# Two-layer hybrid encoder trunk on eight cores: exponentials of the decays in SBUF, and another order of TensorE's work in the output stage

**Profile.** How to read it: one execution, slowest core, us unless ns; L and a number is a source line. 1 busy time by engine, 2 the same in 40 slices (tenths; PEclk the granted TensorE clock), 3 DMA queues, 4 the chain that set the end, 5 groups by cost and what they waited for, 6 DMA issues and landing times.

```text
span 2224.1 us, 51141 instructions; the slowest of 8 cores (2201.6 to 2224.1 us)
## 1 busy us (share of the span) xinstructions
PE 1971.3 (89%) x16372; PEld 1095.9 (49%) x16372; DVE 1344.0 (60%) x2090; ACT 1500.1 (67%) x2266; POOL 926.7 (42%) x915
## 2 busy tenths in 40 slices
PE   2998999989988999599879989998998889985998
PEld 0455666545555565244434456664455555652443
DVE  2674454536789256688836644544567881666885
ACT  1568999746688567567633499996557875774663
POOL 2793110145412165377836711101453122644774
PEclk9999999989999999599999999999999999996999
DMA  9115000010654676596650050001007547755874
GB/s 188 49 39 79 11 9 11 11 30 4 129 166 138 130 171 173 163 266 224 201 119 1 1 82 11 9 11 37 1 7 155 160 132 135 185 150 174 265 258 152
DMA packets 199591, 235.75 MB, mean 106 GB/s; under 512 B 43036, under 2 KB 152604, under 8 KB 197288
## 3 DMA queue, kind: packets, MB, share of 16 engines
q1 hardware_dynamic: 148808, 199.84, 28.7%
q0 software_dynamic: 50528, 32.64, 11.5%
HBM read 185.65 MB, written 75.76 MB: 118 GB/s over the span
## 4 chain that ended last, share of the span: by engine, by line
PE 66%; DVE 9%; issue 8%; ACT 8%; DMA 7%; POOL 1%; DVEq 0%; ACTq 0%; SPq 0%; POOLq 0%; another core or an unknown queue 0%; PEldq 0%; PEld 0%
PE psall L528 17%; PE psall L828 11%; PE psall L1511 7%; PE psall L811 7%; PE psall L1892 5%; DMA arena<-w_in 4%; PE psall L1537 3%; PE psall L1022 2%; DVE arena L2016 2%; ACT arena L869 2%; ACT arena L1112 2%; PE psall L996 2%; DMA arena<-na_tab 2%; PE psall L1556 2%; PE psall L1530 2%
## 5 line engine op out<-in xcount | busy, mean ns | idle before, releaser
L528 PE MATMUL psall<-arena 128*128 128x512 bf16 x2048 | 472.0, 390 | 57.9 <-DMA arena<-w_in 37.0
L869 ACT ACTIVATE arena<-psall 128x1024 bf16<-128x1024 f32 x512 | 476.9, 1052 | 16.2 <-PE psall L811 15.0
L528 PEld LDWEIGHTS psall<-arena 128*128 128x128 bf16 x2048 | 200.6, 100 | 301.7 <-issue 85.9
L828 PE MATMUL psall<-arena 128*128 128x129 bf16 x4096 | 333.5, 223 | 10.1 <-DVE arena L900 5.5
L828 PEld LDWEIGHTS psall<-arena 128*128 128x128 bf16 x4096 | 236.4, 98 | 136.7 <-issue 132.2
L1892 PE MATMUL psall<-arena 128*128 128x512 bf16 x1024 | 244.8, 384 | 25.7 <-DVE arena L1984 22.9
L1140 DVE TENSOR_TENSOR arena<-arena 128x640 bf16<-128x640 f32 (+1 forms) x256 | 198.7, 811 | 34.9 <-ACT arena L1112 31.7
L811 PE MATMUL psall<-arena 64*128 64x512 bf16 x1024 | 201.6, 386 | 12.8 <-ACT arena L869 9.6
L879 POOL TENSOR_SCALAR arena<-arena 128x4 f32<-128x4 f32 x32 | 15.7, 489 | 449.4 <-DVE arena L918 449.4
L727 POOL TENSOR_TENSOR arena<-arena 128x16 f32<-128x16 f32 x64 | 191.5, 2992 | 10.1 <-POOL arena L724 1.1
L1462 POOL TENSOR_TENSOR arena<-arena 128x512 bf16<-128x512 f32 x128 | 134.1, 1076 | 128.3 <-ACT arena L1628 97.1
(11 more groups left out here) (197 smaller groups left out, 3536.3 us busy)
## 6 DMA issues: line engine op xcount, KB each, us to landing
arena<-x SPq DMA_DIRECT2D x48, 512.0 KB, 5.9
arena<-na_tab SPq DMA_DIRECT2D x16, 1344.0 KB, 8.4
arena<-w_in POOLq DMA_DIRECT2D x20, 1024.0 KB, 20.7
sz_d<-arena SPq DMA_DIRECT2D x64, 256.0 KB, 2.6
xs_d<-arena SPq DMA_DIRECT2D x64, 256.0 KB, 3.3
arena<-xs_d SPq DMA_DIRECT2D x32, 512.0 KB, 4.7
arena<-s_d SPq DMA_DIRECT2D x64, 256.0 KB, 5.2
arena<-sz_d SPq DMA_DIRECT2D x32, 512.0 KB, 6.1
```

The lines of the kernel that those rows point to most:

```text
L528: t = e.matmul(out, c.hdnT[:, k, tt * 128:(tt + 1) * 128], w, start=(k == 0), stop=(k == 7))
L828: t = e.matmul(c.bank(4 + bk)[:, off:off + 129], D.Pt[i % 3][:, a * 128:(a + 1) * 128], D.V[:, kt, h, :], start=(kt == 0 and off == 0), st ...
L869: e.activation(out=D.Pt[i % 3], in_=c.psall[:, (i % 2) * 1024:(i % 2 + 1) * 1024], func=AF.Exp).then_inc(c.a_P, 1)
```

**Old kernel.**

| | before |
|---|---|
| time, median of 3 (range) | 2227.51 us (2226.81 to 2228.54) |
| profiled execution, its own time | 2225.63 us |
| span of its slowest core (core 5) | 2224.1 us |
| spans of the 8 cores | 2201.6 to 2224.1 us |
| busy PE / DVE / ACT / POOL | 1971.3 / 1344.0 / 1500.1 / 926.7 us |
| chain that ended last, by engine | PE 66%, DVE 9%, issue 8%, ACT 8%, DMA 7% |
| L1892 PE, the output projection's matmuls, x1024 | 244.8 us busy |
| granted clock, mean of core 5 | 0.960 |

**Task.**

```python
SEQ = 2048; D_MODEL = 1024; SSD_HEADS = 16; SSD_CHUNK = 128   # DEPTH = 2, BATCH = 8
...
def _ssd_chunked(x, a, bm, cm):
    ...
    a_cs = jnp.cumsum(a, axis=-1)
    lmat = jnp.exp(_segsum(a))                       # exponentials of the decays
    scores = jnp.einsum('bclhn,bcshn->bhcls', cm, bm) * lmat
    y_diag = jnp.einsum('bhcls,bcshp->bclhp', scores, x)
    ...
    y_off = jnp.einsum('bclhn,bchpn->bclhp', cm, entering) * state_decay_out
    return (y_diag + y_off).reshape(b, L, h, p)
...
    y = y.reshape(b, L, SSD_WIDTH) * jax.nn.silu(z.astype(jnp.float32))
    yg = y.reshape(b, L, SSD_GROUPS, SSD_WIDTH // SSD_GROUPS)
    yg = yg * lax.rsqrt(jnp.mean(yg * yg, axis=-1, keepdims=True) + EPS)
...
    for i in range(DEPTH):
        ...
        y = jnp.concatenate([y_ssd, y_diff, y_na], axis=-1)
        x = x + jnp.einsum('ble,ed->bld', y, w_out[i].astype(y.dtype))
```

**Patch.** The exponentials are written to two new SBUF tiles `S.E` (float32, one for each half of the heads) instead of back into their PSUM bank, and VectorE's multiplication reads them there. TensorE's `mo_A` now waits for the exponentials of the unit before (`m_E`) instead of for their multiplication (`m_M`); the exponentials wait for the multiplication that last read their tile. On TensorE, `mo_A(u + 2)` moves from behind the second eight matmuls of the output half to in front of them. To make room, the scratch output of one squaring on ScalarE shares memory with that of another, and two waits between them are added.

```diff
--- before.py
+++ after.py
@@ -313,7 +313,6 @@
     S.t3 = [A.alloc([128, 512], BF16) for _ in range(2)]
     S.ya = [A.alloc([128, 512], F32) for _ in range(2)]
     S.yb = A.alloc([128, 512], F32)
-    S.sqj = A.alloc([128, 512], BF16)
     S.yy = [A.alloc([128, 512], F32) for _ in range(2)]
     S.ssn = A.alloc([128, 2], F32)
     S.yo = [A.alloc([128, 512], BF16) for _ in range(2)]
@@ -321,11 +320,13 @@
     O = c.O = Ctx()
     O.nwb = A.at(md3, [128, DM], F32)
     O.sqj = A.at(md3 + DM, [128, DM], BF16)
+    S.sqj = O.sqj[:, 0:512]
     O.ss = A.alloc([128, NT], F32)
     O.hb = [A.alloc([128, DM], BF16) for _ in range(2)]
     O.yt = [A.alloc([128, 8, 256], BF16) for _ in range(2)]
     O.xt = [A.alloc([128, DM], F32) for _ in range(2)]
     O.ot = [A.alloc([128, DM], F32) for _ in range(2)]
+    S.E = [A.alloc([128, 4, 128], F32) for _ in range(2)]
     A.release(m)
 
 
@@ -1867,7 +1868,7 @@
     e.wait_ge(c.m_R[ci % 2], 4 * loads(l, ci, 2))
     for hf in range(2):
         if u >= 1:
-            e.wait_ge(c.m_M, 2 * (U - 1) + hf + 1)
+            e.wait_ge(c.m_E, 2 * (U - 1) + hf + 1)
         for d in range(2):
             r = slice(32 * (2 * g + d), 32 * (2 * g + d) + 32)
             t = e.matmul(c.bank(2 * hf + d), S.wT[r, ci, :], c.Rr[ci % 2][r, hf * 512:(hf + 1) * 512])
@@ -1939,10 +1940,10 @@
             t.then_inc(c.o_tr, 1)
         if fuse and tt == NT - 1:
             prep_proj(c, e, 2 * (l + 1), *QK_FIRST[3])
+        if u + 2 < NU:
+            mo_A(c, e, l, u + 2)
         if out_half(u):
             mo_out(c, e, l, *out_half(u), range(8, 16))
-        if u + 2 < NU:
-            mo_A(c, e, l, u + 2)
         if 2 <= u < NU + 2:
             p = u - 2
             P = l * NU + p
@@ -2013,7 +2014,7 @@
                 e.wait_ge(c.m_Y, W - 1)
             for hf in range(2):
                 e.wait_ge(c.m_E, 2 * W + hf + 1)
-                e.tensor_tensor(out=S.Mt[w % 2][:, hf * 4:(hf + 1) * 4, :], in0=c.bank(2 * hf).rearrange("p (h t) -> p h t", t=128),
+                e.tensor_tensor(out=S.Mt[w % 2][:, hf * 4:(hf + 1) * 4, :], in0=S.E[hf],
                                 in1=bc(S.G[:, w, :].unsqueeze(1), [128, 4, 128]), op=ALU.mult).then_inc(c.m_M, 1)
         tt = hdn_tile(u)
         if fuse and tt is not None:
@@ -2088,8 +2089,9 @@
 
 def mo_exp(c, e, l, w, hf):
     e.wait_ge(c.m_sel, 2 * (l * NU + w) + hf + 1)
-    bank = c.bank(2 * hf)
-    e.activation(out=bank, in_=bank, func=AF.Exp).then_inc(c.m_E, 1)
+    if w >= 1:
+        e.wait_ge(c.m_M, 2 * (l * NU + w - 1) + hf + 1)
+    e.activation(out=c.S.E[hf], in_=c.bank(2 * hf).rearrange("p (h t) -> p h t", t=128), func=AF.Exp).then_inc(c.m_E, 1)
 
 
 def mo_act(c, e, l):
@@ -2128,12 +2130,15 @@
             e.wait_ge(c.m_yz, P + 1)
             if p >= 1:
                 e.wait_ge(c.m_sq, P)
+            if fuse and hdn_tile(u) is not None:
+                e.wait_ge(c.o_sq, hdn_tile(u) + 1)
             e.activation(out=S.sqj, in_=S.yy[p % 2], func=AF.Square, accum_out=S.ssn[:, p % 2:p % 2 + 1]).then_inc(c.m_sq, 1)
         tt = hdn_tile(u + 1)
         if fuse and tt is not None:
             e.wait_ge(c.o_add, 2 * (l * NT + tt + 1))
             if tt >= 1:
                 e.wait_ge(c.o_sq, tt)
+            e.wait_ge(c.m_sq, l * NU + min(u, NU))
             e.activation(out=O.sqj, in_=O.ot[tt % 2], func=AF.Square, accum_out=O.ss[:, tt:tt + 1]).then_inc(c.o_sq, 1)
```

**Forecast.** The prediction took TensorE as pacing the second layer's output stage at 5.60 us a unit, then a new loop of 6.4 us. It summed +20 + 5 - 5 = +20 us, to 2247 us, range 2232 to 2264.

**Effect.** The kernel now needs 2.4% more time.

The changed kernel is slower: the ratio to the kernel before is 1.024 (95% interval 1.0226 to 1.0254), so about 53 us on 2227.5 (2227.5 x 0.024). The prediction was 2247 us, with a range up to 2264. The profiled execution took 2275.14 us, its slowest core (core 2) spans 2273.6 us.

What follows compares the result with a forecast made beforehand.

Steps and rivals of the forecast that it cites:

- The loop through the new order: Output stage: second eight, output add, exponentials, next unit's exponent matmuls, next second eight; 6.4 us a turn, 0.8 over 5.6.
- the place of the exponentials: Exponentials' new location, named together with extra waits on ScalarE; claimed to cost next to nothing.
- The second layer: Its output stage: about 25 units at full clock slowed from 5.6 us to the loop's 6.4 us; +20 us.
- The first layer: Its output stage: 26 units of 6.27 us, where VectorE also normalises, each lengthened by 0.15 to 0.3 us; +5 us.
- the gap of the loop: First layer: the gap in the 6.4 us loop, into which VectorE's normalising work was said to fit.
- The first units: Before unit 5, no output add, so the loop is open; earlier PSUM release takes 5 us off, both layers together.

**Why the prediction had the side right and the size wrong.**

The prediction said +20 us, to 2247 us, with a range up to 2264. Measured were about +53 us by the ratio of 1.024 (2283 us in the median).

**The main cause.** The change makes VectorE's multiplication of the exponentials by the scores read both its inputs from SBUF, beside GpSimd's addition of the two state parts (`ya` + `yb`), which reads and writes SBUF too. Two multiplications then take 2.36 us instead of 1.28 us; one of them stands until the addition is done. That is about 63 us of VectorE's busy time (150.3 us for 128 against 128 x 0.68). VectorE could not absorb it, as it was idle only 0.63 us of a unit of 5.60 us before. And it sits in a loop that sets the pace: output add, first eight projection matmuls, second bank 6 matmul, its product, two multiplications, next output add. With TensorE's old order this loop measured 6.43 us, against units of 5.5 to 5.6 us before. With the exponentials in SBUF and TensorE's old order, cutting that addition to 8 of 512 columns moved the kernel from 1.0226 to 0.9939 of the time before (64 us), while the same cut in the kernel before gave 1.0005 (0.9974 to 1.0036). Another GpSimd operation does the same: with that addition cut, a multiplication beside the gating multiplication took 1.34 us, and 0.68 us in the kernel before. The Trainium skill's page "SBUF — State Buffer", section "SBUF: two separate sides", says that VectorE and GpSimd share one pair of SBUF ports as an exclusive lock, and that a VectorE operation with two SBUF inputs blocks against a GpSimd one that reads SBUF. By that rule an input in PSUM keeps the multiplication clear, and the traces agree: 0.68 us beside the addition with one input in PSUM, 1.76 us with both in SBUF, and 0.68 us again with the addition cut.

**The loop through the new order: right.** The prediction said that the moved exponent matmuls put the next second eight behind the exponentials, and those behind the output add, in a loop of 6.4 us, above TensorE's own pace. With the addition cut to 8 columns and the new order kept, this loop stood in the trace by itself at 6.31 us per unit, and the kernel took 1.0064 of the time before; with the old order as well it took 0.9939. So the order costs 1.3% (1.0064 / 0.9939) when nothing else is slow, 20.8 us of it in the second layer's stage (187.1 against 166.3 us). In the changed kernel it hides behind the other loop, of 6.43 us: taking the order back alone moved the ratio only from 1.0240 to 1.0226, within the intervals.

**That "the place of the exponentials" costs "next to nothing": the step that failed.** The prediction gave this term nothing and no reason, and so took the multiplication at its old 0.68 us, though the diff changes where one of its inputs lies and the trace of the kernel before has GpSimd's addition of 1.27 us beside it. It was the largest term of the change, and it was missing from the sum: +1.08 us for each pair (2.36 against 1.28 us), some 64 us of the kernel's time when it acts alone, with the old order.

**The second layer: near the right size, partly by accident.** Predicted +20 us, measured +24.8. The forecast unit of 6.4 us was nearly met (6.44 and 6.65 us by turns), but the slower multiplications alone, with the old order, give the same units, and the order alone gives 6.31 us. That the two loops are so nearly equal, and so hide each other, was luck.

**The first layer: mis-sized.** The prediction gave +5 us, as VectorE's normalising work was to fit into the gap of the loop; measured +27.2. Where the addition was cut short and only the order stayed, VectorE sat idle 1.54 us of a unit without normalising work and 0.48 us of one with it, so the work took about 1.06 us of the gap. The slower multiplications take as much (1.08 us) and come in every unit. With the gap gone, a unit with normalising takes 7.6 us and one without 6.65 us at least, against 6.7 and 5.9 before. With the short addition and the new order this stage took 193.8 us, 1.4 more than before and 7.2 more than with the old order (186.5), near the +5 of the prediction, so the reasoning on the gap itself was sound. Some 4.5 us of the +27.2 are TensorE's clock: behind the first units, four units of core 5 ran partly at its lower level against one before, for about 1.5 us each.

**The first units: right in kind, and only without the conflict.** The prediction took off 5 us for both layers, since the PSUM banks come free earlier. The first five units took 26.7 us before in either layer. In the changed kernel they took 27.6 us in the first layer and 26.6 us in the second, so it gained nothing there. With the addition cut, in either order, they took 22.8 and 22.2 us: the earlier release is worth 3.9 and 4.5 us, more than the 5 us in sum that were predicted, and the slow multiplications ate it.

**What stays open.** The new order with the exponentials in PSUM was not tried. Nor was it tried how much is left if the whole addition is kept and moved to another moment, or what the earlier release of the banks gives by itself.

**What to carry to other kernels.**

When a change moves an operand from PSUM to SBUF, price its reader anew: look in the timeline at what GpSimd does at that moment, and take a VectorE operation with two SBUF inputs as waiting for a GpSimd operation that reads SBUF, and the other way round, as here. Look too at how much of a unit that engine is idle: here 0.63 us could not hold 1.08 us more. In a stage where several loops are close to the pace, list them all with the new durations, and take the longest. Here two of 6.3 and 6.4 us covered each other: undoing the order alone gave back 0.1% of the time, undoing the slow multiplications alone 1.8%, and only the kernel without both (units of 5.4 and 5.6 us) showed that each by itself costs 1.3% and 2.9%. Before moving matmuls that wait for a far engine in front of others that feed that same engine, check whether this closes a loop.

**What the runs showed of the hardware that was not expected.**

The conflict is mutual: GpSimd's addition of 128x512 grew from 1.27 to 1.58 us (median of 64), while one of the two multiplications grew from 0.68 to 1.76 us. Even the addition cut to 8 columns pays. It took 0.20 us beside a multiplication with one input in PSUM, and 0.51 us in the median beside one with both in SBUF. The first line is from the kernel before with the short addition, the second from the kernel with the exponentials in SBUF, the old order and the short addition (ns, min/median/max):

```profile
L2070 POOL TENSOR_TENSOR arena<-arena x64: 199/201/203, 925.7 to 2196.7; 128x8 f32<-128x8 f32 x64
```

```profile
L2071 POOL TENSOR_TENSOR arena<-arena x64: 199/512/662, 924.3 to 2185.2; 128x8 f32<-128x8 f32 x64
```

TensorE's clock fell more often, too. In the first layer of the changed kernel (core 2), after a wait of 2.04 us for the output add, the next matmuls ran slower:

```profile
1069.05 2.33 PE L1893 MATMUL psall<-arena 128*128 128x512 bf16 x8 [2.04 <-DVE arena L1985]
1071.17 0.63 PE L1919 MATMUL psall<-arena 128*128 128x512 bf16 x1
```

and the stretches around it (us; PE, PEld, DVE, ACT, POOL busy; granted clock; DMA share; GB/s) show the level:

```profile
1066.00:1069.00 3.00, 1.01 (x8) 0.44 (x6) 3.00 (x4) 1.11 (x2) 2.85 (x4) 1.00 0.47 157
1069.00:1073.00 4.00, 3.95 (x24) 2.17 (x25) 2.26 (x5) 1.80 (x3) 1.77 (x2) 0.67 0.65 175
```

A lone matmul of 512 columns takes 0.63 instead of 0.38 us there; the mean granted clock of 0.67 lies between the levels of 1.2 and 2.4 GHz, so part of the stretch ran at the lower one. From its sixth unit on (950.7 us), the stage has five stretches of 3.4 us at a granted clock of 0.50 on core 2, for example:

```profile
995.30:998.70 3.40, 3.40 (x19) 1.67 (x18) 1.21 (x3) 1.80 (x3) 0.88 (x1) 0.50 0.86 211
```

The units with them took 8.1 to 8.3 us instead of 6.7, some 1.5 us more each. A sixth unit of 8.3 us lost its time otherwise: it ran at full clock but for its end, and TensorE waited 2.88 us at a stretch. Each of the five stretches began in a wait of 2.0 to 2.9 us or within 1.4 us of its end, but six other waits of 2.04 us had none behind them. In the kernel before, one unit held such a stretch (7.5 instead of 5.9 us), and TensorE's last wait ahead of it was of 1.3 us. So what made the clock fall stays open. With the short addition and the new order no wait of TensorE in these units was longer than 1.4 us, and the granted clock was 1.00 throughout.
